# Four PSUM banks for the entry transposes, query tiles loaded ahead of most weights, and first products by column block, in a hybrid decoder layer on eight cores

### What does this kernel compute?

```python
h = rmsnorm(x, norm_g[l])
proj = h @ w_in[l]
(cv_a, cv_b, cv_gate, fq, fk, fv, f_logit, fox_gate, mq, mem_gate) = jnp.split(proj, SPLITS, axis=-1)
u = cv_a * jax.nn.sigmoid(cv_b)
u = causal_depthwise_conv(u, conv_w[l], conv_b[l])      # 31 taps
u = jax.nn.silu(layernorm(u, conv_ln_g[l], conv_ln_b[l]))
y_conv = (u @ w_conv_pw[l]) * jax.nn.silu(cv_gate)
logf = jax.nn.log_sigmoid(f_logit + b_f[l])
y_fox = fox_attention(fq, fk, fv, logf) * jax.nn.silu(fox_gate)   # 8 heads of 128, causal, forgetting bias
mk, mv = jnp.split(rmsnorm(mem, mem_norm_g[l]) @ w_mem_kv[l], 2, axis=-1)   # 256 memory tokens
y_mem = memory_attention(mq, mk, mv) * jax.nn.silu(mem_gate)      # 4 heads of 128
x = x + jnp.concatenate([y_conv, y_fox, y_mem], axis=-1) @ w_out[l]
return rmsnorm(x, final_g)
```

### Which lines change?

The transposes use four banks in turn, two of them borrowed from the memory attention's scores, so a tile waits for the copies of the tile two before it. The 512 KB halves of the first weights are issued after x tile 6 has landed (before: after tile 3). The slots at the start are put in another order: the first products run by column block, one at a time between the transposes. The first convolution taps, some foldings, the layer norm's slots and some K foldings move to other places, and the first six loads of output weights wait for the last square of x.

```diff
--- before.py
+++ after.py
@@ -313,6 +313,8 @@
             pam = [pT[i][:].rearrange("p a b -> p (a b)").bitcast(F32) for i in range(2)]
             pmo = [ps(p2, f"pmm_{10 + i}", [128, 512], F32) for i in range(4)]
             pSm = [ps(p2, f"pSm_{i}", [128, 512], F32) for i in range(2)]
+
+            pTt = [pT, [pSm[i][:].bitcast(BF16).rearrange("p (a b) -> p a b", b=128) for i in range(2)]]
             uflat = uext[:].rearrange("p c j t -> p (c j t)")
             d_xb = [sem(f"d_xb{i}") for i in range(4)]
             d_convw, d_wpw, d_grep, d_mg, d_ident = sem("d_convw"), sem("d_wpw"), sem("d_grep"), sem("d_mg"), sem("d_ident")
@@ -372,39 +374,46 @@
                         for qc in range(3 if kind in "ab" else 2):
                             put(kind, wi, ct, qc)
 
-            oslots += [("N", 0), ("N", 1), ("T", 0), ("N", 2), ("T", 1), ("N", 3), ("T", 2), ("N", 4), ("T", 3), ("N", 5), ("N", 6), ("N", 7)]
-            def put_qc(kind, wi, qc):
-                for t in range(2):
-                    put(kind, wi, t, qc)
-
-
-
-            put_qc("b", 0, 0)
-            put_qc("a", 1, 0)
-            oslots += [("T", 4), ("T", 5), ("T", 6), ("T", 7), ("N", 8), ("N", 9)]
-            put_qc("b", 0, 1)
-            put_qc("a", 1, 1)
+            oslots += [("N", 0), ("N", 1), ("T", 0), ("N", 2), ("N", 3), ("T", 1), ("T", 2), ("T", 3), ("N", 4), ("N", 5)]
+
+
+
+            put("b", 0, 0, 0)
+            oslots += [("T", 4), ("N", 6), ("T", 5), ("N", 7), ("T", 6), ("T", 7), ("N", 8)]
+            put("b", 0, 0, 1)
+            put("b", 0, 1, 0)
+            oslots += [("N", 9)]
+            put("b", 0, 1, 1)
+            for t in range(2):
+                put("a", 1, t, 0)
+                put("a", 1, t, 1)
+                oslots += [("T", 8 + t)]
             put("b", 2, 0, 0)
             put("b", 2, 0, 1)
-            oslots += [("T", 8), ("T", 9), ("N", 10), ("N", 11)]
-            put_qc("b", 0, 2)
-            put_qc("a", 1, 2)
+            for t in range(2):
+                put("b", 0, t, 2)
+            for t in range(2):
+                put("a", 1, t, 2)
+            oslots.append(("FV", 0))
             put("b", 2, 1, 0)
+            oslots += [("CV", 0, 6), ("FV", 1), ("N", 10)]
             put("b", 2, 1, 1)
-            oslots += [("T", 10), ("T", 11), ("FV", 0)]
-            put_qc("b", 2, 2)
-            fv, fs = 1, 0
+            oslots += [("FV", 2), ("N", 11)]
+            put("b", 2, 0, 2)
+            put("b", 2, 1, 2)
+            oslots += [("T", 10), ("T", 11)]
+            fv, fs = 3, 0
             for t in range(2):
                 for qc in range(3):
                     put("a", 3, t, qc)
-                    if qc != 1:
+                    if (t, qc) in ((0, 1), (1, 0), (1, 1)):
                         oslots.append(("FV", fv))
                         fv += 1
             for wi in range(4, 16):
                 kind = groups[wi][0]
                 n0 = len(oslots)
                 put_group(wi)
-                behind = {"mq": (1, 3), "fg": (2, 5, 7) if wi == 12 else (2, 5), "mg": (2, 5)}.get(kind, ())
+                behind = {"mq": (1, 3), "fg": (2, 5), "mg": (2, 5)}.get(kind, ())
                 if wi == 13:
                     behind = (1, 3, 5, 7)
                 tail = oslots[n0:]
@@ -426,18 +435,18 @@
                 oslots.append(("MP", r))
                 if r % 2 == 1 and r < 15:
                     oslots.append(("MS", r // 2 + 1))
-                if r == 2:
+                if r == 4:
                     oslots.append(("LS",))
-                if r in (3, 5):
+                if r in (5, 7):
                     for qc in range(2):
-                        put("lm" if r == 3 else "lq", None, 0, qc)
-                if r in (7, 8):
-                    oslots.append(("SR", r - 7))
-                if r == 7:
+                        put("lm" if r == 5 else "lq", None, 0, qc)
+                if r in (9, 11):
+                    oslots.append(("SR", (r - 9) // 2))
+                if r == 8:
                     oslots.append(("RS",))
-                if 9 <= r < 13:
-                    oslots.append(("U", r - 9))
-                if r >= 8:
+                if r >= 12:
+                    oslots.append(("U", r - 12))
+                if r >= 10:
                     oslots.append(("FK", fk))
                     fk += 1
             for j in range(NJ):
@@ -450,6 +459,10 @@
                     oslots.append(("US", i))
             for i in range(8):
                 put("pw", None, i // 2, i % 2)
+                if i in (3, 7):
+                    oslots.append(("FK", fk))
+                    fk += 1
+            assert fk == 16
 
             wbuf = [wi % 6 if wi < 18 else wi % 2 for wi in range(len(groups))]
             wold = [max([v for v in range(wi) if wbuf[v] == wbuf[wi]], default=None) for wi in range(len(groups))]
@@ -546,7 +559,7 @@
                     e.dma_start(out=xT[0][:, a:a + 8, :], in_=xT_d[0, :, a:a + 8, :]).then_inc(d_xT[0], 16)
 
                 load_half(0, 0)
-                e.wait_ge(d_xb[3], 16)
+                e.wait_ge(d_xb[2], 32)
                 load_half(0, 1)
                 for wi in range(1, 5):
                     load(wi)
@@ -571,17 +584,18 @@
                             e.wait_ge(d_ident, 16)
                         e.wait_ge(s_h, t + 1)
                         for half in range(2):
-                            if t > 0:
-                                e.wait_ge(*tr_evac(t - 1, half))
+                            if t > 1:
+                                e.wait_ge(*tr_evac(t - 2, half))
                             for kk in range(8):
                                 k = half * 8 + kk
-                                inst = e.transpose(out=pT[half][:, kk, :], in_=hb[t % 4][:, k * 128:(k + 1) * 128], identity=ident[:])
+                                inst = e.transpose(out=pTt[t % 2][half][:, kk, :], in_=hb[t % 4][:, k * 128:(k + 1) * 128], identity=ident[:])
                             inst.then_inc(s_tr, 1)
                     elif slot[0] == "MS":
                         a = slot[1]
                         qc, hh = a // 4, a % 4
                         if a == 0:
                             e.wait_ge(*nev("mv"))
+                            e.wait_ge(*tr_evac(11, 1))
                         for mt in range(2):
                             if a > 0:
                                 e.wait_ge(s_mex, 2 * (a - 1) + mt + 1)
@@ -596,7 +610,6 @@
                             e.wait_ge(s_ym, 2 * (r - 2) + 2)
                         else:
                             e.wait_ge(*tr_evac(10, 1))
-                            e.wait_ge(*tr_evac(11, 1))
                         for i in range(2):
                             jq = 2 * half + i
                             for mt in range(2):
@@ -680,7 +693,7 @@
                         if t % 2 == 0:
                             for half in range(2):
                                 e.wait_ge(s_tr, 2 * t + half + 1)
-                                e.copy(out=tile_dst(t, half), in_=pT[half][:]).then_inc(s_trA, 1)
+                                e.copy(out=tile_dst(t, half), in_=pTt[0][half][:]).then_inc(s_trA, 1)
                     elif slot[0] == "MS":
                         a = slot[1]
                         for mt in range(2):
@@ -692,8 +705,9 @@
                         square(e, slot[1])
                     elif slot[0] == "FV":
                         k = slot[1]
+                        if k in (0, 3, 7):
+                            e.wait_ge(s_h, {0: 9, 3: 10, 7: NTL}[k])
                         if k == 0:
-                            e.wait_ge(s_h, NTL)
                             e.wait_ge(d_gcol, 16)
                         e.wait_ge(d_xp[k % 3], 16 * (k // 3 + 1))
                         e.activation(out=wv[:, k, 0:1024], in_=xp[k % 3][:], func=AF.Copy, scale=g_col[:, k:k + 1]).then_inc(s_fdA, 1)
@@ -810,7 +824,7 @@
                         if t % 2 == 1:
                             for half in range(2):
                                 e.wait_ge(s_tr, 2 * t + half + 1)
-                                e.tensor_copy(out=tile_dst(t, half), in_=pT[half][:]).then_inc(s_trV, 1)
+                                e.tensor_copy(out=tile_dst(t, half), in_=pTt[1][half][:]).then_inc(s_trV, 1)
                     elif slot[0] == "MP":
                         r = slot[1]
                         a, half = r // 2, r % 2
@@ -826,6 +840,10 @@
                             e.scalar_tensor_tensor(out=ymem[:, j, hh * 128:(hh + 1) * 128], in0=pam[r % 2][:, i * 129:i * 129 + 128],
                                                    scalar=rec[:, r % 2, i:i + 1], in1=gmem[:, j, hh * 128:(hh + 1) * 128],
                                                    op0=ALU.mult, op1=ALU.mult).then_inc(s_ym, 1)
+                    elif slot[0] == "CV":
+                        e.wait_ge(d_convw, 32)
```

(9 more changed lines are left out.)

### What did one profiled run look like?

One profiled execution on the slowest core, in us unless ns is written; L12 is line 12 of the kernel. 1 busy time (PEld: TensorE's weight loads), 2 busy tenths in 40 slices (PEclk: granted clock), 3 DMA queues, 4 the chain that ended last, 5 costly groups with the idle time before them and its releaser, 6 DMA issues.

```text
span 1686.4 us, 32783 instructions; the slowest of 8 cores (1672.9 to 1686.4 us)
## 1 busy us (share of the span) xinstructions
PE 1614.8 (96%) x10830; PEld 975.8 (58%) x10968; DVE 755.6 (45%) x1815; ACT 932.4 (55%) x1860; POOL 64.4 (4%) x101
## 2 busy tenths in 40 slices
PE   2999999999999999999999999999999999899997
PEld 1454787445565656566666656565565665555443
DVE  4349998613343444344434433343343433244443
ACT  4441334462487867677777767665654654532332
POOL 1000100012000000000000000000000001001000
PEclk9978899999999999999999999999999999999999
DMA  9976893677423233324241515154162451908542
GB/s 248 241 144 130 166 189 107 125 200 176 97 98 57 95 50 109 63 89 72 86 103 49 124 34 139 32 138 93 59 144 43 121 118 50 189 2 186 177 140 91
DMA packets 51855, 192.96 MB, mean 114 GB/s; under 512 B 8048, under 2 KB 12784, under 8 KB 44144
## 3 DMA queue, kind: packets, MB, share of 16 engines
q0 software_dynamic: 13792, 65.54, 24.5%
q1 hardware_dynamic: 33456, 121.12, 22.2%
q10 hardware_dynamic: 4448, 4.19, 0.8%
HBM read 243.79 MB, written 12.58 MB: 152 GB/s over the span
## 4 chain that ended last, share of the span: by engine, by line
PE 87%; DMA 6%; ACT 3%; issue 2%; DVE 1%; another core or an unknown queue 0%; POOL 0%; DVEq 0%; ACTq 0%; SPq 0%; POOLq 0%
PE pm L1045 24%; PE pm L1031 23%; PE pmm L660 10%; PE pO L1079 8%; PE pS L1066 7%; PE pm L1097 6%; PE pmm L654 4%; DMA xp<-x_all 4%; DMA wv<-w_out 2%; PE pmm L663 1%; DMA xb<-x_own 1%; PE pmm L656 0%; PE pmm L658 0%; ACT P L1157 0%; ACT xp L262 0%
## 5 line engine op out<-in xcount | busy, mean ns | idle before, releaser
L1031 PE MATMUL pm<-wv,xT 128*128 128x384 bf16 (+1 forms) x3072 | 515.5, 309 | 0.3
L1045 PE MATMUL pm<-xT,wk 128*128 128x512 bf16 x1979 | 496.0, 380 | 3.7
L1154 ACT ACTIVATE P<-pS,bdg,rstd 128x128 bf16<-128x128 f32 x512 | 233.0, 456 | 287.1 <-PE pS L1066 190.4
L1031 PEld LDWEIGHTS pm<-wv,xT 128*128 128x128 bf16 x3072 | 285.6, 98 | 117.1 <-issue 0.2
L1045 PEld LDWEIGHTS pm<-xT,wk 128*128 128x128 bf16 x2048 | 185.0, 98 | 149.1 <-issue 1.4
L1157 ACT ACTIVATE P<-pS,bnd,rstd 128x384 bf16<-128x384 f32 (+2 forms) x448 | 264.2, 590 | 0.0
L1079 PEld LDWEIGHTS pO<-V,P 128*128 128x128 bf16 x2304 | 189.2, 98 | 122.4 <-issue 8.0
L1079 PE MATMUL pO<-V,P 128*128 128x129 bf16 x2304 | 256.9, 221 | 3.1 <-DVE P L1252 1.0
L1066 PE MATMUL pS<-qT,KT 128*128 128x384 bf16 (+3 forms) x732 | 236.7, 323 | 8.9 <-ACT P L1157 8.2
L1160 ACT ACTIVATE P<-pS,bnd,rstd 128x384 bf16<-128x384 f32 (+2 forms) x256 | 169.7, 671 | 91.3 <-PE pS L1066 76.5
L1191 DVE CAST KT<-pm 128x512 bf16<-128x512 f32 x128 | 88.4, 690 | 235.7 <-PE pm L1045 233.2
(11 more groups left out here) (135 smaller groups left out, 871.7 us busy)
## 6 DMA issues: line engine op xcount, KB each, us to landing
xp<-x_all SPq DMA_DIRECT2D x128, 512.0 KB, 4.6
xT<-x_t POOLq DMA_DIRECT2D x32, 1024.0 KB, 13.1
wb<-w_pack POOLq DMA_DIRECT2D x44, 512.0 KB, 12.1
xp<-w_in SPq DMA_DIRECT2D x32, 512.0 KB, 4.9
xb<-x_own SPq DMA_DIRECT2D x8, 1024.0 KB, 13.8
xo<-x_own SPq DMA_DIRECT2D x8, 1024.0 KB, 6.4
out<-obuf SPq DMA_DIRECT2D x16, 512.0 KB, 2.7
wv<-w_out POOLq DMA_DIRECT2D x8, 512.0 KB, 20.2
```

The costliest lines, as they stand in the source:

```text
L1031: inst = e.matmul(out=pm[gi % 2][:, 0:w], lhsT=x_[:, k, i * 128:(i + 1) * 128], rhs=wv[:, k, c0:c0 + w], start=(k == 0), stop=(k == 15))
L1045: inst = e.matmul(out=pm[gi % 2][:], lhsT=wk[:, k, h * 128:(h + 1) * 128], rhs=x_[:, k, :], start=(k == 0), stop=(k == 15))
L1154: inst = e.activation(out=P[t % NPB][:, 0:128], in_=pS[t % 2][:, 0:128], func=AF.Exp, bias=bdg[c % 2][:, kt, h:h + 1], scale=r_)
```

### What were the times without the change?

| | before |
|---|---|
| median time of 3 executions | 1692.12 us (1687.3 to 1716.57) |
| profiled execution | 1688.18 us |
| its span, slowest core (core 6) | 1686.4 us |
| spans of the eight cores | 1672.9 to 1686.4 us |
| TensorE busy | 1614.8 us (96%) |
| ScalarE, VectorE busy | 932.4 us, 755.6 us |
| mean granted TensorE clock, by core | 0.978 to 0.991 |

### What happened to the run time?

Run time went up by 1.5%.

| | before | changed |
|---|---|---|
| median of 4 executions | 1703.74 us (1687.3 to 1716.57) | 1717.47 us (1707.41 to 1718.08) |
| ratio | | 1.015 (95% interval 1.0082 to 1.0218) |
| profiled execution, its span | 1688.18 us, 1686.4 us | 1717.44 us, 1715.7 us |
| TensorE busy on the core shown | 1614.8 us | 1651.4 us |

The change made the kernel slower in this comparison; 1675 us had been forecast.

The account below looks back on a forecast made before the run. TensorE was taken to bound the core, so only its gaps could be won: 5 + 2 + 5 + 7 = 19 us, taken as 16 from about 1691, giving 1675 us. Range 1662 to 1689 us.

Parts of the forecast that it names:

- the throttled period: Projection stage: from 40 us on TensorE is busy nearly all the time, first at about 0.81 clock, then full clock.
- The strongest way to slower: Late weights and a denser start stretch the time at 0.81 by 100 us, costing 20 us or more: 1712 us; slower 0.02.
- Step 1: Start: first product perhaps 3 us earlier, tiles 4 to 7 sooner, 5 us saved; tiles 8 to 11, half the copy waits, 2 us.
- Step 2: Memory attention: spreading square roots, table loads and reciprocals recovers about 5 us, from TensorE's 3.94 us idle and slower next products.
- Step 3: Around 1440 us: six 1 MB output-weight loads move behind the last square, into 1480 to 1520 us; about 7 us saved.

### Why was the prediction wrong?

The forecast was 1675 us, 1% faster, within 1662 to 1689 us; the changed kernel took 1717 us. Two steps failed: the sum took the throttled period as one, as it stood, with full clock behind it, and had no term for a second, which came and cost about 28 us; and it counted 7 us saved for the new entry, which lost about 5.

**Main cause: TensorE's clock, in a second stretch at 0.81 that the kernel before has less often.** In the profiled execution two pairs of cores were granted 0.81 of the clock twice, from 126.8 to 289.5 us and from 370.7 to 532.4 us, and took 1708 to 1716 us (mean 1712.0); the other two pairs, with the same program and no such stretch, took 1668 to 1675 us (mean 1671.8). That is 40 us, and the slowest core sets the time. An execution with only the early stretch on a pair shows about 11 us for it (1686.8 and 1680.7 us), one with only the late stretch about 28 us (1703.0 and 1697.6 us against 1676.2 and 1669.0 us). The late one costs most since it lies where TensorE is busy without a gap (162 of 162 us, 855 matmuls against 1052); the early one lies beside the convolution, 157 us of work on VectorE, which ends at 284 to 286 us on the throttled and at 284 to 285 us on the other cores and hides a part. The kernel before is not free of the late stretch: in later runs 2 of 9 executions show it on the one chip of three that gave such stretches (1713.7 and 1714.9 us), and two of its four in the main comparison took 1715 and 1717 us, which fits it, though their clocks are not on record.

**What the change did to bring it.** It moved the layer norm's slots so that TensorE waits 3.41 us for the last ymem (the output of the memory attention), ahead of the transposes of that output; the clock falls to half there and comes back, and 6 us later it fell to 0.81. Covering this one wait with two gate products, and changing nothing else, brought the time to 1686.5 us, with the late stretch plainly on none of 32 pairs of cores and one pair unclear. On the same chip the changed kernel with only its output-weight loads put back took 1718.5 us (the late stretch on 10 of 24 pairs), the old entry with the new later slots 1706.1 us (8 of 20), and the kernel before 1688.8 us (2 of 36 pairs). The wait makes the stretch far more frequent and is not the whole cause: in the profiled execution itself the two pairs without a stretch had the same wait and the same fall to half; with four norms moved up the list and the wait kept, 2 of 12 pairs had the late stretch; and on a third chip the changed kernel had the same wait of 3.41 us and the same fall to half, no 0.81 followed, and it took 1680.8 us against 1686.4 us, ratio 0.9964. Why some chips and pairs throttle, and why there, no run settled. Also open is why before, whose wait of 3.94 us near 328 us lets the clock fall in the same way, has the late stretch less often. That such a wait alone brings the stretch was not shown: the kernel before with only its U slots (the last step of the layer norm) late did not get it (TensorE waited 1.14 us) and took 1686.8 us, on a second chip that gave no such stretches.

The Trainium skill, "TensorE: Matmul & The Clock Gate", Part 1, tells of a peak-current limiter that takes a die to 13/16 of the clock (81.2%) and holds it while the load lasts. The level agrees with the 0.81 of these traces. The extent does so in single executions only: in one of 1969.5 us, with the gate products ahead, the four cores of one die had means of 0.811 to 0.817. The stretches that made the change slower are of another kind: they took pairs of cores, not dies, and ended after 162 us while TensorE stayed busy, and on two chips no 162 us stretch was seen at all.

**The strongest way to slower was named and left out of the range.** The prediction said that a denser start might stretch the throttled period by 100 us for 20 us or more, 1712 us in all; the range ended at 1689 us, and slower by over 2% had a chance of 0.02. The size was near (162 us more, 28 us), the place was wrong: no longer period, but a second one, and not set off by the start. The times and clocks of before gave notice that was not used: of its three executions one took 1716.57 us, 29 us over the lowest, about the price of one late stretch, and the mean clocks of its cores (0.978 on six, 0.990 on two) showed that a stretch comes on some cores and not on others.

**Step 1, the entry: 5 us saved, and 2 us by the four banks.** Wrong in sign. The first product did come 4 us earlier (34.2 against 38.2 us, mean of the eight cores). But tiles 6 and 7 were held up by the slot order: ScalarE began tile 6's norm at 44.55 us, though the tile had landed by 35.55 us, as it stood behind the product's eviction and a copy. "Loaded ahead of the weights they come earlier" was true of the DMA and not of the norm. TensorE waited 8.54 and 2.04 us. The prediction also held that "only TensorE's gaps can be won", but on cores without a stretch VectorE's convolution bounds this part: TensorE later waits for VectorE, 8.4 us on one core of the changed kernel and 16.9 us on one with the old entry. In the changed kernel the taps begin 6 us earlier (100 against 106 us) but stand still for 12 us while the norms of tiles 10 and 11 pass. So, on cores without a stretch, the old entry with all else as changed began its last tap at 277 us and the V products, which open stage two, at 384.4 to 385.8 us, the changed kernel at 283 to 285 us and 388.4 to 392.1 us: a loss of about 5 us. Moving four norms up the list brought the products from 58.34 to 47.91 us. The four banks did take the waits of tiles 8 to 11 for copies away; the wait of 5.4 us for the norm of tile 11 ate it.

**Step 2, the memory attention: 5 us saved.** The wait of 3.94 us in the middle and the products at low clock behind it went, and the wait of 3.41 us at the end came. Cores without a stretch began the V products at 386.7 and 387.5 us before and at 384.4 to 385.8 us with the later slots alone: 2 us. The step failed by asking only what leaves the old place, and not where VectorE's work goes.

**Step 3, the output weights: 7 us saved.** Right. TensorE's busy time from 1440 to 1480 us went from 33.4 to 39.6 us; putting the loads back cost 6 to 7 us from the first V product to the end. One row was misread on the way: ScalarE's wait of 12.5 us for x lies at 418 us, and the longest near 1440 us is 4.2 us.

**The sum without the clock** is by the parts as measured 6 + 2 - 5 = 3 us saved, against 5.6 us for the whole (1680.8 against 1686.4 us) on the chip with no stretch; the other 2.6 us are put down to no part, and 16 had been forecast. With the two order faults mended (the gate products ahead and the four norms earlier) the kernel took 1671.0 and 1673.0 us on the two chips without long stretches, ratios 0.9903 and 0.9915: there the gain forecast was to be had, by another order.

### What carries over to other kernels?

When a change moves waits of TensorE about, look at where the clock will fall and what follows: a wait of 3 us ahead of a long dense section costs more than its length if the chip answers with a throttled stretch, and a product that is ready can be put into it. A tile that is loaded earlier helps only if the slot that consumes it also stands earlier on the engine that takes slots in order. And compare cores of one execution first: the same program on pairs with and without a throttled stretch separates the clock from the work without any further run.

### What did the runs show of the hardware?

A third clock level, 0.81, came and went in stretches of about 162 us (161.3 to 162.7 us in five kernels, in some with a dip to half of 3.4 us inside), on pairs of cores at once, and cores of different pairs entered it within 1.5 us of each other. It came 4 to 7 us after the clock had returned from half in the changed kernel (on core 0 from 122.1 to 126.8 us and from 364.4 to 370.7 us) and 24 to 27 us after the clock first went up in the kernel before (on core 0 from 41.6 to 68.0 us), but most returns brought none. Of the three chips of the experiments one gave such stretches, to all kernels run on it; the profiled executions on the second showed pieces of 3.7 to 4.9 us at 0.81 and those on the third none, and on both the kernel before had all cores of the executions counted at 0.988 or more. The median of the kernel before was nevertheless the same on all three, 1686 to 1689 us. That fits the cost of its early stretch on the first chip, where pairs with it took about 1678 and 1686 us and pairs without it about 1672 and 1680 us: most of it is hidden behind the convolution.
